# Other PSUM banks for the feed-forward gates, and one block sum made by VectorE instead of an adding transfer

**Trace summary.** One profiled execution on the slowest core, in us unless ns is written; L12 is line 12 of the kernel. 1 busy time (PEld: TensorE's weight loads), 2 busy tenths in 40 slices (PEclk: granted clock), 3 DMA queues, 4 the chain that ended last, 5 costly groups with the idle time before them and its releaser, 6 DMA issues.

```text
span 817.4 us, 10533 instructions
## 1 busy us (share of the span) xinstructions
PE 800.9 (98%) x4250; PEld 670.9 (82%) x4250; DVE 593.2 (73%) x597; ACT 460.0 (56%) x591; POOL 82.0 (10%) x140
## 2 busy tenths in 40 slices
PE   8999999999998999999999999999999989999997
PEld 6897898888886788888889889988888777888885
DVE  6799897567679587667489869964658786866762
ACT  6467966644445465545355787764426556556441
POOL 3841000000220101000011100000004010000000
PEclk9999999999999999999999999999999999999999
DMA  9776443545478698883476745444645597998601
GB/s 300 244 259 203 154 158 104 180 133 210 154 250 245 166 332 240 233 276 103 155 219 221 256 145 164 155 125 148 242 155 176 181 253 190 328 264 264 212 10 53
DMA packets 86386, 160.68 MB, mean 197 GB/s; under 512 B 7377, under 2 KB 27969, under 8 KB 86338
## 3 DMA queue, kind: packets, MB, share of 16 engines
q1 hardware_dynamic: 80000, 147.42, 52.7%
q0 software_dynamic: 6336, 12.58, 9.0%
q10 hardware_dynamic: 2, 0.00, 0.0%
HBM read 158.95 MB, written 1.05 MB: 196 GB/s over the span
## 4 chain that ended last, share of the span: by engine, by line
PE 84%; DVE 7%; POOL 3%; DMA 3%; ACT 2%; issue 1%; DVEq 0%; POOLq 0%; ACTq 0%
PE work L770 12%; PE work L772 12%; PE work L771 12%; PE acc L770 8%; PE acc L772 8%; PE acc L771 8%; DVE weights_lo L1529 3%; PE work L762 3%; PE work L763 3%; PE work L764 3%; PE work L856 3%; PE work L857 2%; PE work L858 2%; DMA q_feat<-in_w_ffn_up 2%; ACT weights_hi L1142 1%; POOL angle L636 1%
## 5 line engine op out<-in xcount | busy, mean ns | idle before, releaser
L1529 DVE TENSOR_TENSOR weights_lo<-weights_raw,weights_hi 128x2048 fp32r<-128x2048 f32 x114 | 260.2, 2291 | 93.7 <-ACT weights_hi L1142 93.5
L1142 ACT ACTIVATE weights_hi<-weights_raw 128x2048 fp32r<-128x2048 f32 x116 | 221.5, 1916 | 149.5 <-PE work L772 71.8
L770 PE MATMUL work<-weights_hi,act_a_hi 128*128 128x512 f32 x416 | 165.6, 398 | 0.0
L772 PE MATMUL work<-weights_hi,act_a_lo 128*128 128x512 f32 x416 | 163.2, 392 | 0.0
L771 PE MATMUL work<-weights_lo,act_a_hi 128*128 128x512 f32 x416 | 163.2, 392 | 0.0
L770 PE MATMUL acc<-weights_hi,act_b_hi 128*128 128x512 f32 x240 | 94.8, 395 | 0.0
L772 PE MATMUL acc<-weights_hi,act_b_lo 128*128 128x512 f32 x240 | 93.7, 390 | 0.0
L771 PE MATMUL acc<-weights_lo,act_b_hi 128*128 128x512 f32 x240 | 93.4, 389 | 0.0
L770 PEld LDWEIGHTS work<-weights_hi,act_a_hi 128*128 128x128 f32 x416 | 78.9, 190 | 17.2 <-issue 0.8
L772 PEld LDWEIGHTS work<-weights_hi,act_a_lo 128*128 128x128 f32 x416 | 78.8, 189 | 16.9
L771 PEld LDWEIGHTS work<-weights_lo,act_a_hi 128*128 128x128 f32 x416 | 78.9, 190 | 15.7
(11 more groups left out here) (215 smaller groups left out, 1263.1 us busy)
## 6 DMA issues: line engine op xcount, KB each, us to landing
weights_raw<-in_w_in SPq DMA_DIRECT2D x43, 1024.0 KB, 5.2
weights_raw<-in_w_ffn_gate SPq DMA_DIRECT2D x16, 1024.0 KB, 7.3
weights_raw<-in_w_ffn_up SPq DMA_DIRECT2D x12, 1024.0 KB, 7.5
weights_raw<-in_w_ffn_down SPq DMA_DIRECT2D x12, 1024.0 KB, 6.0
weights_raw<-in_w_pa SPq DMA_DIRECT2D x8, 1024.0 KB, 5.0
weights_raw<-in_w_pb SPq DMA_DIRECT2D x8, 1024.0 KB, 5.0
weights_raw<-in_w_o SPq DMA_DIRECT2D x8, 1024.0 KB, 4.9
weights_raw<-in_w_ffn_up POOLq DMA_DIRECT2D x6, 1024.0 KB, 10.2
```

The lines of the kernel that those rows point to most:

```text
L770: mm(dst, xh, wh, start=first, stop=False)
L772: return mm(dst, xl, wh, start=False, stop=final)
L1142: activate(w_hi[:, SLOT[n], :], raw_slot(RAWS[n]), ACT.Copy).then_inc(hi_done.sem, 1)
L1529: v.tensor_tensor(w_lo[:, SLOT[n], :], raw_slot(RAWS[n]), bits(w_hi[:, SLOT[n], :]), ALU.subtract).then_inc(split_done.sem, 1)
```

**Starting point.**

| what | value |
|---|---|
| median of 3 runs | 819.21 us (819.04 to 821.93) |
| profiled execution | 819.21 us, its span 817.4 us |
| TensorE (PE) busy | 800.9 us, 98% |
| VectorE (DVE) busy | 593.2 us, 73% |
| ScalarE (ACT) busy | 460.0 us, 56% |
| GpSimd (POOL) busy | 82.0 us, 10% |
| granted TensorE clock, mean | 0.993 |

**Reference program.**

```
xn = rmsnorm(x);  proj = xn @ w_in        # lru_x | lru_gate | q | k | v | gate A | gate B
y_a = rg_lru(conv(lru_x)) * gelu(lru_gate) @ w_pa
y_b = sliding-window attention with sinks (q, k, v) @ w_pb
x = x + rmsnorm((sigmoid(gA) * y_a + sigmoid(gB) * y_b) @ w_o)
h = rmsnorm(x)
x = x + rmsnorm((silu(h @ w_ffn_gate) * (h @ w_ffn_up)) @ w_ffn_down)     # D_FF = 2816
```

**Change tried.** It has four parts. In `work_bank_uses` the feed-forward uses from ("fg", 2) on swap the pair of banks 0, 1 with the pair 2, 3. The sum of three blocks for s3 is made by VectorE (a second `block_sum`, behind the split of s2) instead of by a transfer that adds; `summed` now has two counts a unit, and ScalarE waits for s3's sum by it. GpSimd's issue for it, with its wait, is gone. `x_sums_lo` is called at ("fu", 0) instead of ("fg", 2).

```diff
-    uses += two("fg", 2, 0) + two("turn_f", 0, 2) + [(("sa", 0), 2), (("sb", 0), 3), (("sd", 0), 3)] + two("fg", 4, 0)
-    uses += two("fg", 6, 0) + two("turn_f", 2, 2) + [(("sa", 1), 2), (("sb", 1), 3)] + two("turn_f", 4, 0)
-    uses += [(("sd", 1), 3)] + two("fg", 8, 0)
-    uses += two("fgu", 0, 0) + two("turn_f", 6, 2) + two("turn_f", 8, 2) + [(("turn_f", 10), 0)]
+    uses += two("fg", 2, 2) + two("turn_f", 0, 0) + [(("sa", 0), 0), (("sb", 0), 1), (("sd", 0), 1)] + two("fg", 4, 2)
+    uses += two("fg", 6, 2) + two("turn_f", 2, 0) + [(("sa", 1), 0), (("sb", 1), 1)] + two("turn_f", 4, 2)
+    uses += [(("sd", 1), 1)] + two("fg", 8, 2)
+    uses += two("fgu", 0, 2) + two("turn_f", 6, 0) + two("turn_f", 8, 0) + [(("turn_f", 10), 2)]
...
-        SUMS = {("s", 7 * u + 2): u + 1 for u in range(2)}
+        SUMS = {("s", 7 * u + i): 2 * u + m for u in range(2) for i, m in ((2, 1), (3, 2))}
...
-        summed = signal("block_sum_done", 2)
-        sum_loaded = {3: signal("three_block_sum_loaded", 32), 5: signal("second_column_sum_loaded", 32), 6: signal("whole_sum_loaded", 32)}
+        summed = signal("block_sum_done", 4)
+        sum_loaded = {5: signal("second_column_sum_loaded", 32), 6: signal("whole_sum_loaded", 32)}
...
-                            pool.wait_ge(*summed.at(l, u + 1))
+                            pool.wait_ge(*summed.at(l, 2 * u + 1))
                             add_block(u, 5, 2, 3)
-                            pool.wait_ge(*split_done.at(l, AT["s", 7 * u + 2] + 1))
-                            add_block(u, 3, 0, 3)
                             pool.wait_ge(*split_done.at(l, AT["s", 7 * u + 3] + 1))
                             add_block(u, 6, 0, 1)
...
-                elif PLAN[n][0] == "s" and PLAN[n][1] % 7 in (3, 5, 6):
+                elif PLAN[n][0] == "s" and PLAN[n][1] % 7 in (5, 6):
...
-                if name == "s" and j % 7 == 0:
-                    block_sum(l, j // 7, 0, 2)
-
-            def block_sum(l, u, to, what):
+                if name == "s" and j % 7 in (0, 2):
+                    block_sum(l, j // 7, j % 7)
+
+            def block_sum(l, u, i):
+                to, what = {0: (0, 2), 2: (0, 3)}[i]
...
-                    if (name, j) == ("fg", 2):
+                    if (name, j) == ("fu", 0):
                         x_sums_lo()
```

**Outcome.** Run time went up by 1.7%.

The kernel after takes 834.46 us (median of 4 runs, 833.73 to 835.99) against 820.37 us for the kernel before beside it (4 runs, 819.04 to 821.93). The ratio is 1.0174, with a 95% interval of 1.0146 to 1.0201. The forecast was 834.2 us, between 830.0 and 838.0. The profiled execution of after took 834.85 us, with a span of 833.1 us against 817.4.

The account below looks back on a forecast made before the run. TensorE bounds the kernel, busy 800.9 of 817.4 us. New wait and slow clock, 6.61 + 6.62 + 2 x 2.0 = 17.2 us, less 2.23 for the second stall: +15.0 on 819.21, 834.2 us, range 830.0 to 838.0.

Parts of the forecast that it names:

- step 1: Bank swap: TensorE's wait for product (0, 1) moves from turn_f(0) to ahead of ("fg", 2), 11.55 us in layer 1.
- step 2: x_sums_lo ahead of product (0, 1) on VectorE: product 2.41 us later; the old place hid this beside ("fg", 3).
- C (step 4): Cost of TensorE's slow clock between resumption and ("s", 0): 2.0 us taken per layer, 0 to 2.7 possible.
- The upper bound, 2.7: Most the slow clock would cost, from the kernel's start: 2.7 us if 5.9 to 11.3 was all at half rate.
- the 2 to 5 us that the prediction named as a sign: Sign of a right forecast: two low clock stretches of 2 to 5 us.
- step 5: Third block sum on VectorE: the stall at ("s", 3), 1.29 and 0.94 us, goes, with 5.5 us in hand.
- What is late next: Nearest panel to come late after the change: ("fg", 4), ready at 282.2 and wanted at 285.9.
- A: Rival: TensorE passes the waiting work and fills the wait, 821.6 us; 0.04 together with B.
- B: Rival: banks do not bind, the wait stays in turn_f(0), 2.41 us longer, 821.8 us; 0.04 together with A.
- C (a time of 817): Rival: relief from the removed adding transfer at ("s", 3) decides, 817.0 us or below 815; chance 0.03.
- D: Rival: wait taken bank by bank, 12 matmuls of ("fg", 2), 2.7 us, run first in each layer: 828.8 us; 0.04.
- E: Rival: a longer slow clock stretch, costing 4.5 us in both layers, gives 839 us; chance 0.03.

Follow-up runs that it names:

- e5: Kernel after, with bank 3 for ("fg", 2)'s second tile claimed only ahead of that tile's 12 matmuls: 829.09 us, ratio 1.012.
- e2: Kernel before with only the four bank lines of the change: 832.6 us, ratio 1.0157.
- e4: Kernel after with the old banks; VectorE sum and early x_sums_lo kept: 823.38 us, ratio 1.0043.
- e12: e11 with the banks of the kernel after: 820.61 us, ratio 1.0011.
- e7: Kernel after with x_sums_lo back at ("fg", 2); new banks and VectorE sum kept: 832.63 us, ratio 1.0161.
- e3: Kernel before with only x_sums_lo moved to ("fu", 0): 826.89 us, ratio 1.0083.
- e1: Kernel before with only the third block sum on VectorE; banks and x_sums_lo as before: 816.94 us, ratio 0.9969.
- e11: e9 with the product (1, 0) ahead of the three-block sum and the split of ("fg", 4) in unit 0: 808.97 us, ratio 0.9872.
- e8: e1 with the product (0, 1) called at ("fu", 0) instead of ("fu", 1): 821.19 us, ratio 1.003.
- e9: e8 with f_hi_part(0) and f_lo_part(0) moved ahead of the split of ("down", 0), x_sums_lo behind it: 814.75 us, ratio 0.9947.
- e6: Kernel after with 48 unread matmuls added in each layer ahead of the claim of banks 2 and 3: 830.88 us, ratio 1.0143.

**Why the prediction was right, and where not.**

*The time.* 834.2 forecast and 834.46 measured, but the nearness of the two is partly luck: the forecast added 15.0 us to a profiled execution of 819.21, while the kernel before measured 820.37 beside the kernel after, and the difference of medians is 14.1. The kernel before varies by 6 us from one execution to the next (last section).

*The banks (step 1).* Right. The wait stands ahead of ("fg", 2), it is 11.50 us by the rows (247.33 to 258.83) where 11.55 was worked out, and it is the product (0, 1) through bank 3 (e5). e2, e4 and e12 take the bank lines alone: 12.7, 11.1 and 11.6 us. What step 1 leaves out is how much of the wait is the swap and how much is VectorE's order. The wait is 11.3 us, 8.9 with `x_sums_lo` out of the way (e7), and 4.5 with the split and the sum of the first block out of the way as well (e12).

*x_sums_lo (step 2).* 2.41 us on the path, measured 2.40 in the kernel after, and seen again as 5.5 against 3.1 us in e3 and e4. The sentence that in the old place the passes hid beside ("fg", 3) was wrong in part: they delay f_lo_part(0), for which ("s", 0) waits 1.0 us in e2 and e7. In the kernel before, the slow clock after the first stall covered it. This did not touch the sum, which compared the two real kernels, but the price of that line alone in the kernel after is about 2 us, not 4.8 (e7).

*C (step 4).* 2.0 us a layer assumed. From resumption to ("s", 0) the two layers took 13.44 and 14.47 us where 11.77 would do, so C was 1.67 and 2.70, 0.4 more in all. The upper bound, 2.7, taken from the kernel's start, was just reached, and the longer slow stretch, about 5.5 us, was a little over the 2 to 5 us that the prediction named as a sign.

*The third sum (step 5).* In the kernel after the second stall is gone and ("s", 3) has its panel early: the low part ran at 283.58 and was done at 285.9, the time worked out, with TensorE there at 291.43. So the 2.2 us of the sum came out (2.3 measured). That the VectorE sum is what wins them is shown only for the old banks: 3.5 us with the early x_sums_lo (e3, e4), and 2.9 us by medians in the kernel before (e1). With the new banks and the late x_sums_lo the stall is gone without it (e2), and it is worth nothing (e2, e7). The kernel after without the VectorE sum was not run, so its share there stays open.

*What is late next.* I named ("fg", 4), and that holds only when all else is mended (e11). Nearer by far was f_lo_part(0), then the product (1, 0) (e1, e8, e9). I had followed the bank of ("fg", 2) but not the banks of ("s", 0) and ("s", 2) in the same list.

*The rivals.* A fell: in 11.35 us nothing behind the waiting matmul started. B is what e4 measured, 823.4 instead of 821.8, and C (a time of 817) is e1's 816.9: both are real prices, of kernels without the bank lines. D is e5: 829.1 measured, 828.8 worked out. E, a slow stretch that costs 4.5 us in both layers, was not met: the most was 2.70.

**What to carry to other kernels.**

Before a use is moved to another buffer, look up which use held that buffer last and who frees it: a wait moves to the place of the new claim, and everything between the two places loses its cover. Here a swap that looks like a renaming cost 11 to 13 us. The new bank's last reader could not run until the work just ahead of the claim was done, and VectorE had other work queued ahead of that reader, which made up most of the wait. And when a wait in front of an in-order queue is mended, walk on to the next claim before timing: three steps in a row had to move (e8, e9, e11) until the kernel was 11 us faster than before, the sum on VectorE included, and the first of them alone made it slower.

**What the runs showed that I had not expected.**

The clock after the same 3.1 us wait falls in one execution and not in another. Before, the granted clock was 0.50 behind it. In e1 it was not (timeline, then busy time by stretch):

```profile
256.09 0.63 PE L954 MATMUL work<-identity,lru_uc 128*128 128x128 f32 x4 [3.10 <-DVE lru_uc L1901]
```

```profile
256.00:263.00 7.00, 6.10 (x28) 4.82 (x28) 6.96 (x7) 3.66 (x5) 1.12 (x1) 1.00 1.05 231
```

Of e1's 12 executions 3 have a mean granted clock of 0.999 or 1.000 and 9 have 0.994 or 0.995. The 58 timings of the kernel before beside the experiments show the spread: 816.6 us with a mean granted clock of 1.00, 822.7 us with 0.992. e11, which has no wait over 0.5 us in that part, keeps within 0.9 us and at 0.998 to 0.999.

This also bears on what the sum on VectorE is worth. In 7 of the 58 timings the clock stayed at 0.999 or above, and there the kernel before took 816.6 to 817.6 us, which is the time of e1 (816.94). Nine of e1's executions took 816.6 to 817.5 us, three of them at 0.999 or 1.000 and six at 0.994 or 0.995; the other three took 818.5 to 818.7. So the sum seems to win its 2.9 us only where the clock had fallen. There is no trace of the kernel before at full clock, so this is a reading of the timings; it is not shown that the second stall is missing there.

And the slow stretch differs in length from one place to the next: behind the same 11.35 us wait in one execution it lasted about 3.4 us in layer 1 and 5.5 us in layer 2 (the rows under e6), behind the 4.5 us of e12 4.6 and 2.9 us:

```profile
251.60:256.20 4.60, 4.52 (x11) 3.58 (x12) 4.60 (x3) 1.91 (x1) 0.00 (x0) 0.50 1.04 409
652.70:655.60 2.90, 2.85 (x7) 2.30 (x8) 2.90 (x2) 1.16 (x1) 0.00 (x0) 0.50 1.05 424
```
